# Two mixers of a fused transformer kernel: expert weights loaded by halves into places as they come free, two low halves on GpSimd

## The chip, the cores and the metric

The kernel runs on one core of a Trainium2 chip. The metric is the device time of one execution in microseconds; before the change it is 2076.36 us, the median of three runs (2074.45 to 2080.01).

## What is computed

256 tokens of 1024 channels in float32 go through two layers of a first model and two of a second. The part around the change is the first model:

```python
for layer in range(DEPTH):
    h = rms_norm(x, norm_mix_g[layer])
    if layer % 2 == 0:
        x = x + mixer_ab(h, ...)
    else:
        x = x + mixer_rglru(h, ...)
    h = rms_norm(x, norm_ffn_g[layer])
    x = x + hierarchical_moe(h, ...)
```

The recurrent mixer projects `h` to a gate and an input branch, runs a 4-tap convolution, two gates per head and a linear recurrence over the positions, and projects back:

```python
gate = gelu(gate); xr = causal_conv(xr, conv_w) + conv_b
r, i = sigmoid(xh @ w_a + b_a), sigmoid(xh @ w_x + b_x)
a = exp(LRU_C * r * log_sigmoid(lam)); b = sqrt(1 - a*a) * (i * xr)
hseq = associative_scan(a, b)
return (gate * hseq) @ w_out
```

The mixture of experts has 32 experts per layer, each with a gate, an up and a down matrix of 2 MB, and all 96 of them are loaded whatever the tokens choose. The second model (two layers of feed-forward, mixer, feed-forward) is not touched.

## The kernel before, in words

**Stages.** The program runs `ab`, `moe0`, `lru`, `moe1` and then six stages of the second model. Each engine has its own program, written in the order in which it is to run, and semaphores join them: `products` counts what TensorE has finished, `rounded` and `acted` ScalarE, `remainder` and `vec` VectorE, `pooled` GpSimd. SyncE issues all transfers in one queue; a wait in its program holds back every transfer behind it.

**Dense weights.** They come in chunks of 1 MB into six places (`dense_ring`). For most chunks ScalarE rounds each half of the chunk (`hi`, L1246) and VectorE forms the remainder (`lo`, L1673), and TensorE multiplies with both (L550 to L552). A chunk's place is free once its remainders are made. Chunks `("lru", 8)` and `("lru", 9)` are multiplied as they were loaded, in `whole_by_rows` (L785), and free their places when those products are done.

**Expert weights.** 96 matrices of 2 MB a layer are numbered in the order of their loading. They go to places made of other tiles: three in `expert_ring_a`, three in `expert_ring_b`, three that are two dense places each (`extra`, drawn from `EXTRA[l]`), the first 4096 columns of `work`, and `spare_place`. Four matrices are issued between the last dense chunks of a mixer (in `ab` and `lru`), the next ones as dense places, `work` and the places of the weight halves come free. `EXTRA` is ((2, 3), (4, 5), (0, 1)) in layer 0 and ((4, 5), (2, 3), (0, 1)) in layer 1. When the mixer's last product is done, `first_matrix`'s place is filled by quarters as the first gate products read it (L2490), and from then on each matrix waits for the last reader of its place (L2470).

**The end of the recurrent mixer.** ScalarE takes four roots (L1395), four Gelu (L1398), then rounds chunks `("lru", 10)` and `("lru", 11)` (L1246) and the four pairs of the mixer's output `gy` (L1404). VectorE runs `scan` (L1911, L1913) and `gated` (L1876) on four pairs of heads, with the remainders of chunks 10 and 11 (four L1673) between `gated(2)` and `scan(3)`, and then the remainders of `gy`. TensorE goes from the gate chunks `("lru", 4)` to `("lru", 7)` to `whole_by_rows`, whose three steps wait for `gy` 0 and 1, 2, and 3, then to chunks 10 and 11.

What SyncE does between a mixer's last chunk and the expert stage is the loop at L2575:

```python
for i, both in enumerate(EXTRA[l]):
    for d in both:
        old = [k for k in order[:last] if place_of[k] == d][-1]
        SP.wait_ge(products if old in AS_LOADED else remainder, old, 1)
    experts(l, n, n + 1)
```

Of the kernel before, what the change touches and what calls it, by code (L numbers as in the profile page):

```python
# [176 lines left out]
def build(nc, a, out, known):  # L177
# [195 lines left out]
    splits = set(halved)  # L373

# [158 lines left out]
    def pe_program(_):  # L533
# [36 lines left out]
        def tile_products(key, b, ready, x=h_halves, ks=range(KD), between=None):  # L570
            w = weights(key)
            for f in range(2):
                if f and between:
                    between()
                PE.wait_ge(remainder, key, f)
                for n, k in enumerate(ks):
                    PE.wait_ge(*ready(k))
                    ins = triple(bank[b][:, f * T:(f + 1) * T], [v[:, f, k, :] for v in w],
                                 [v[:, k, :] for v in x], n == 0, n == KD - 1)
                ins.then_inc(products.up(key, f), 1)  # L580
# [648 lines left out]
    def act_program(_):  # L1229
# [112 lines left out]
        def lru():  # L1342
# [50 lines left out]
            for g in range(4):  # L1393
                ACT.wait_ge(vec, "factor", g)
                S.activation(pair(hT, g), pair(hT, g), ACTF.Sqrt).then_inc(acted.up("root", g), 1)  # L1395
            for j in range(4):
                ACT.wait_ge(vec, "scaled_gate", j)
                S.activation(pair(lru_gate, j), pair(lru_gate, j), ACTF.Gelu_apprx_tanh).then_inc(acted.up("gelu", j), 1)  # L1398
            hi(("lru", 10))
# [269 lines left out]
    def dve_program(_):  # L1669
# [163 lines left out]
        def lru():  # L1833
# [89 lines left out]
            lo(("lru", 10))  # L1923
            lo(("lru", 11))
# [473 lines left out]
    def pool_program(_):  # L2398
# [27 lines left out]

        for s in ROUTED:
            first_sums(s)
# [5 lines left out]
    def sp_program(_):  # L2434
# [128 lines left out]
        done = RING  # L2563
        for l in range(2):
            last = order.index(("ab", 13) if l == 0 else ("lru", 11)) + 1
            for i, n in enumerate(range(done, last)):
# [8 lines left out]
            for i, both in enumerate(EXTRA[l]):  # L2575
                for d in both:
                    old = [k for k in order[:last] if place_of[k] == d][-1]
                    SP.wait_ge(products if old in AS_LOADED else remainder, old, 1)
                experts(l, n, n + 1)
                n += 1  # L2580
                if i == l:

                    if l == 0:
                        SP.wait_ge(remainder, "y", 3)
                    else:
                        SP.wait_ge(remainder, "gy", 3)
                        SP.wait_ge(products, ("lru", 9), 1)
                    experts(l, n, n + 1)
                    n += 1
# [83 lines left out]
```

## Time and profile before

| | |
|---|---|
| median of three runs | 2076.36 us |
| profiled execution, device time | 2074.32 us |
| its span, first to last instruction | 2072.4 us |
| TensorE busy | 1843.8 us (89%) |
| VectorE busy | 1014.7 us (49%) |
| ScalarE busy | 703.5 us (34%) |
| GpSimd busy | 39.2 us (2%) |
| transfers | 626.59 MB, mean 302 GB/s |
| granted TensorE clock, mean | 0.967 |

The profiled execution took 1.9 us more than its span and stands 2.0 us under the median of the runs. Times in the text count from the start of the span. The stages of the first model take the first half: `ab` to about 100 us, `moe0` to 531, `lru` to about 620, `moe1` to about 1060; the second model takes the rest. A transfer row gives the instant when SyncE issued it; the time to landing stands in another view.

### The profile page before, as it was taken

What the parts mean: (1) busy time and instruction counts of PE and PEld (TensorE: products, weight loads), DVE (VectorE), ACT (ScalarE), POOL (GpSimd) and SP (SyncE); (2) the same over time, 40 slices, a digit from 0 to 9 for tenths busy, and PEclk for the clock granted to TensorE, in tenths of its full rate; (3) what the DMA queues carried; (4) which work ended last, traced back from release to release, by engine and by line L of the source; (5) the groups of instructions that cost most, each with busy time, mean ns of one, the idle gap of its engine ahead of it and who ended that gap; (6) DMA issues with size and microseconds to landing.
All of it is one profiled execution on the core that took longest, in us unless ns stands there. A gap on an engine that the chain in (4) does not pass through costs nothing.

```text
span 2072.4 us, 31532 instructions
## 1 busy us (share of the span) xinstructions
PE 1843.8 (89%) x13948; PEld 1438.9 (69%) x13948; DVE 1014.7 (49%) x1434; ACT 703.5 (34%) x1049; POOL 39.2 (2%) x46
## 2 busy tenths in 40 slices
PE   9987776676998866677799999999999999999999
PEld 7944433344894433343478889998888888999888
DVE  5722110111672111011158777877777667787666
ACT  6310000000651000000055555655546445465553
POOL 0000000000000000000000003000000000300000
PEclk9999999989999999899899999999999999999999
DMA  9899999999979999999985554545555556445552
GB/s 397 338 415 429 430 430 431 430 429 425 407 323 419 430 430 429 430 431 430 426 326 194 192 207 174 182 170 185 184 204 193 190 183 216 175 160 183 186 195 88
DMA packets 64654, 626.59 MB, mean 302 GB/s; under 512 B 7168, under 2 KB 7296, under 8 KB 14464
## 3 DMA queue, kind: packets, MB, share of 16 engines
q1 hardware_dynamic: 64512, 624.50, 75.6%
q8 instruction: 113, 1.85, 0.3%
q14 instruction: 29, 0.24, 0.0%
HBM read 623.42 MB, written 1.05 MB: 301 GB/s over the span
## 4 chain that ended last, share of the span: by engine, by line
PE 72%; DMA 19%; DVE 4%; ACT 2%; SPq 2%; issue 1%; DVEq 0%; ACTq 0%
PE ps L606 14%; PE ps L609 7%; DMA dense_ring<-in_moe_w_down 7%; PE ps L869 7%; PE ps L550 6%; PE ps L552 6%; PE ps L551 6%; DMA expert_ring_a<-in_moe_w_down 5%; PE ps L860 5%; PE ps L1093 4%; PE ps L1072 4%; DMA work<-in_moe_w_down 3%; PE ps L849 3%; PE ps L885 3%; PE ps L1077 2%; PE ps L1097 2%
## 5 line engine op out<-in xcount | busy, mean ns | idle before, releaser
L1673 DVE TENSOR_TENSOR w_lo<-dense_ring,w_hi 128x1024 fp32r<-128x1024 f32 x398 | 468.9, 1222 | 54.8 <-ACT w_hi L1246 53.7
L1246 ACT CAST w_hi<-dense_ring 128x1024 fp32r<-128x1024 f32 x398 | 397.0, 1048 | 47.2 <-PE ps L552 26.1
L606 PE MATMUL ps<-h_both,w_hi 128*128 128x512 f32 x1344 | 337.3, 393 | 0.8 <-DVE work L2152 0.8
L606 PEld LDWEIGHTS ps<-h_both,w_hi 128*128 128x128 f32 x1344 | 241.8, 189 | 45.5 <-DVE work L2152 2.2
L2019 DVE TENSOR_TENSOR work<-work,ps 128x256 f32<-128x256 f32 x32 | 13.5, 421 | 484.4 <-ACT work L1437 484.4
L609 PEld LDWEIGHTS ps<-h_both,w_lo 128*128 128x128 f32 x1344 | 183.3, 190 | 13.1
L550 PE MATMUL ps<-h_both,w_hi 128*128 128x256 f32 x656 | 188.5, 287 | 0.4 <-DVE h_both L1679 0.3
L609 PE MATMUL ps<-h_both,w_lo 128*128 128x256 f32 x1344 | 187.4, 282 | 0.0
L552 PE MATMUL ps<-h_both,w_lo 128*128 128x256 f32 x656 | 185.6, 283 | 0.0
L551 PE MATMUL ps<-h_both,w_hi 128*128 128x256 f32 x656 | 185.6, 283 | 0.0
L1437 ACT ACTIVATE work<-ps 128x256 f32<-128x256 f32 x32 | 12.3, 384 | 484.6 <-PE ps L860 484.6
L860 PE MATMUL ps<-expert_ring_a,work 128*32 128x256 f32 x1216 | 114.6, 449 | 53.7 <-DMA expert_ring_a<-in_moe_w_up 29.2
L869 PE MATMUL ps<-dense_ring,work 128*32 128x512 f32 (+1 forms) x400 | 124.7, 559 | 16.3 <-DMA expert_ring_b<-in_moe_w_down 7.7
L550 PEld LDWEIGHTS ps<-h_both,w_hi 128*128 128x128 f32 x656 | 125.8, 192 | 1.9 <-DVE h_both L1679 0.8
L551 PEld LDWEIGHTS ps<-h_both,w_hi 128*128 128x128 f32 x656 | 125.8, 192 | 0.2
L552 PEld LDWEIGHTS ps<-h_both,w_lo 128*128 128x128 f32 x656 | 125.7, 192 | 0.0
L860 PEld LDWEIGHTS ps<-expert_ring_a,work 128*32 128x32 f32 x1216 | 61.2, 129 | 92.8 <-issue 74.2
L2152 DVE TENSOR_TENSOR work<-ps,work 128x512 f32<-128x512 f32 x87 | 60.1, 690 | 106.7 <-ACT work L1509 106.3
L860 PE MATMUL ps<-expert_ring_b,work 128*32 128x256 f32 x1088 | 88.1, 397 | 19.9 <-DMA expert_ring_b<-in_moe_w_gate 6.3
L869 PE MATMUL ps<-expert_ring_b,work 128*32 128x512 f32 (+1 forms) x288 | 92.1, 575 | 15.2 <-DMA expert_ring_b<-in_moe_w_down 9.3
L1509 ACT COPY work<-ps 128x512 f32<-128x512 f32 x87 | 50.9, 585 | 154.5 <-PE ps L609 154.1
L860 PE MATMUL ps<-dense_ring,work 128*32 128x256 f32 x992 | 99.3, 392 | 3.7 <-ACT work L1452 3.7
(319 smaller groups left out, 2852.1 us busy)
## 6 DMA issues: line engine op xcount, KB each, us to landing
dense_ring<-in_dense SPq DMA_DIRECT2D x207, 1024.0 KB, 4.9
expert_ring_b<-in_moe_w_up SPq DMA_DIRECT2D x20, 2048.0 KB, 39.9
expert_ring_a<-in_moe_w_gate SPq DMA_DIRECT2D x19, 2048.0 KB, 42.7
expert_ring_a<-in_moe_w_up SPq DMA_DIRECT2D x19, 2048.0 KB, 41.4
dense_ring<-in_moe_w_down SPq DMA_DIRECT2D x17, 2048.0 KB, 35.7
dense_ring<-in_moe_w_gate SPq DMA_DIRECT2D x17, 2048.0 KB, 39.9
expert_ring_b<-in_moe_w_down SPq DMA_DIRECT2D x14, 2048.0 KB, 44.8
dense_ring<-in_moe_w_up SPq DMA_DIRECT2D x14, 2048.0 KB, 40.0
```

The costliest lines, as they stand in the source:

```text
L550: mm(o, w[0], x[0], start=start, stop=False, **kw)
L551: mm(o, w[0], x[1], start=False, stop=False, **kw)
L552: return mm(o, w[1], x[0], start=False, stop=stop, **kw)
L606: mm(bank[b + f], w[0][:, f, k, :], h_pairs[:, k, :], start=k == 0, stop=False)
L609: ins = mm(bank[b + f][:, 0:T], w[1][:, f, k, :], h_halves[0][:, k, :], start=False, stop=k == KD - 1)
L849: ins = mm(bank[b][:, (k % 4) * P:(k % 4 + 1) * P], h_tok[:, tt * D + k * P:tt * D + (k + 1) * P], pick[:, tt * P:(tt + 1) * P], start=tt ...
L860: ins = mm(bank[2 + pr][c:c + CAP, m * half:(m + 1) * half], xs[:, k, (2 * pr + x) * CAP:(2 * pr + x + 1) * CAP], w[:, k, hf * half:(hf + ...
L869: return mm(bank[b][r0:r0 + CAP, cols], hidT[pr][:, c:c + CAP], w[:, parts, f, :], start=f == 0, stop=f == FE - 1)
L1072: mm(bank[4 + dt], w[0][:, f, dt * P:(dt + 1) * P], hid_pairs[:, 4 * j + f, :], start=j == f == 0, stop=False, skip_group_check=True)
L1093: mm(bank[E_BANK[s][c][f]], w[0][:, f, k, :], hid_pairs[:, r * KD + k, :], start=r == k == 0, stop=False, skip_group_check=True)
L1246: S.copy(half_of(key, f, 0), tile_of(slot(key), key, f)).then_inc(rounded.up(key, f), 1)
L1673: V.tensor_tensor(half_of(key, f, 1), tile_of(slot(key), key, f), half_of(key, f, 0).bitcast(F32), ALU.subtract).then_inc(remainder.up(key ...
```

## The change

In `lru`, ScalarE rounds chunk 10 ahead of the Gelu instead of behind it; the remainders of chunks 10 and 11 go from VectorE to GpSimd (`less_of`), and TensorE and SyncE wait for GpSimd there. Chunks 10 and 11 are loaded ahead of chunks 8 and 9. In both mixers some 2 MB matrices go out as two transfers of 1 MB, each as its half of the place is free: in layer 0 those of places (2, 3), of `work` and of places (4, 5); in layer 1 those of places (2, 3) and of `work`. The matrix of places (0, 1) stays whole in both.

```diff
--- before.py
+++ after.py
@@ -371,6 +371,7 @@
         held_before[key] = held_by.get(halves_of[key])
         held_by[halves_of[key]] = key
     splits = set(halved)
+    LESS_BY_POOL = [("lru", 10), ("lru", 11)]
@@ -572,7 +573,7 @@
             for f in range(2):
                 if f and between:
                     between()
-                PE.wait_ge(remainder, key, f)
+                PE.wait_ge(pooled if key in LESS_BY_POOL else remainder, key, f)
                 for n, k in enumerate(ks):
                     PE.wait_ge(*ready(k))
                     ins = triple(bank[b][:, f * T:(f + 1) * T], [v[:, f, k, :] for v in w],
@@ -1393,10 +1394,10 @@
             for g in range(4):
                 ACT.wait_ge(vec, "factor", g)
                 S.activation(pair(hT, g), pair(hT, g), ACTF.Sqrt).then_inc(acted.up("root", g), 1)
+            hi(("lru", 10))
             for j in range(4):
                 ACT.wait_ge(vec, "scaled_gate", j)
                 S.activation(pair(lru_gate, j), pair(lru_gate, j), ACTF.Gelu_apprx_tanh).then_inc(acted.up("gelu", j), 1)
-            hi(("lru", 10))
             hi(("lru", 11))
             for g in range(4):
                 ACT.wait_ge(vec, "gy", g)
@@ -1920,8 +1921,6 @@
             gated(1)
             scan(2)
             gated(2)
-            lo(("lru", 10))
-            lo(("lru", 11))
             scan(3)
             gated(3)
             for g in range(4):
@@ -2424,7 +2423,17 @@
             POOL.wait_ge(acted, "sq", s, 2)
             pool_seq(G.tensor_tensor(square_sum, square_sum, q[2], ALU.add), "ss", s)
+        def less_of(key):
+
+            for f in range(2):
+                POOL.wait_ge(rounded, key, f)
+                G.tensor_tensor(half_of(key, f, 1), tile_of(slot(key), key, f), half_of(key, f, 0).bitcast(F32),
+                                ALU.subtract).then_inc(pooled.up(key, f), 1)
+
         for s in ROUTED:
+            if s == "moe1":
+                for key in LESS_BY_POOL:
+                    less_of(key)
             first_sums(s)
         for s in LATER:
             if s[0] == "m":
@@ -2563,7 +2572,7 @@
         done = RING
         for l in range(2):
             last = order.index(("ab", 13) if l == 0 else ("lru", 11)) + 1
-            for i, n in enumerate(range(done, last)):
+            for i, n in enumerate(range(done, last) if l == 0 else [*range(done, last - 4), last - 2, last - 1, last - 4, last - 3]):
                 dense_load(n)
                 if i < 4:
@@ -2572,21 +2581,47 @@
                     experts(l, i, i + 1)
             done = last
             n = 4
-            for i, both in enumerate(EXTRA[l]):
-                for d in both:
-                    old = [k for k in order[:last] if place_of[k] == d][-1]
-                    SP.wait_ge(products if old in AS_LOADED else remainder, old, 1)
+            def emptied(d):
+
+                old = [k for k in order[:last] if place_of[k] == d][-1]
+                SP.wait_ge(products if old in AS_LOADED else pooled if old in LESS_BY_POOL else remainder, old, 1)
+
+            def by_halves(n, both, between=None):
+
+                for h, d in enumerate(both):
+                    emptied(d)
+                    piece(l, n, h, 2)
+                    if between and h == 0:
+                        between()
+
+            def late_work(n):
+
+                SP.wait_ge(vec, "scan", 7)
+                piece(l, n, 1, 2, last=0)
+
+            (first, second, third), w = EXTRA[l], n + 1 + l
+            if l == 0:
+                by_halves(n, first)
+                SP.wait_ge(products, "mixed")
+                piece(l, w, 1, 2, last=0)
+                emptied(second[0])
+                piece(l, n + 2, 0, 2)
+                SP.wait_ge(remainder, "y", 3)
+                piece(l, w, 0, 2, last=0)
+                emptied(second[1])
+                piece(l, n + 2, 1, 2)
+            else:
+                emptied(first[0])
+                emptied(first[1])
                 experts(l, n, n + 1)
-                n += 1
-                if i == l:
-
-                    if l == 0:
-                        SP.wait_ge(remainder, "y", 3)
-                    else:
-                        SP.wait_ge(remainder, "gy", 3)
-                        SP.wait_ge(products, ("lru", 9), 1)
-                    experts(l, n, n + 1)
-                    n += 1
+                by_halves(n + 1, second, lambda: late_work(w))
+                SP.wait_ge(remainder, "gy", 3)
+                SP.wait_ge(products, ("lru", 9), 1)
+                piece(l, w, 0, 2, last=0)
+            emptied(third[0])
+            emptied(third[1])
+            experts(l, n + 3, n + 4)
+            n += 4
             for i, key in enumerate(OUT_CHUNKS[l]):
                 SP.wait_ge(products, key, 1)
                 experts(l, n, n + 1)
```

**SyncE's queue at the end of the `ab` mixer.** The rows begin with the last four dense chunks; `work` is the matrix in the work tile, and the `expert_ring_b` rows go to the places of the weight halves. Before:

```order
L2461 DMA dense_ring<-in_dense 128x2048 [waits remainder] x4
L2470 DMA dense_ring<-in_moe_w_down 128x4096 [waits remainder]
L2470 DMA work<-in_moe_w_down 128x4096 [waits remainder]
L2470 DMA dense_ring<-in_moe_w_gate 128x4096 [waits remainder] x2
L2470 DMA expert_ring_b<-in_moe_w_up 128x4096 [waits products] x2
```

With the change:

```order
L2470 DMA dense_ring<-in_dense 128x2048 [waits remainder] x4
L2499 DMA dense_ring<-in_moe_w_down 128x2048 [waits remainder] x2
L2499 DMA work<-in_moe_w_down 128x2048 [waits products]
L2499 DMA dense_ring<-in_moe_w_gate 128x2048 [waits remainder]
L2499 DMA work<-in_moe_w_down 128x2048 [waits remainder]
L2499 DMA dense_ring<-in_moe_w_gate 128x2048 [waits remainder]
L2479 DMA dense_ring<-in_moe_w_gate 128x4096 [waits remainder]
L2479 DMA expert_ring_b<-in_moe_w_up 128x4096 [waits products] x2
```

Three matrices became six halves with waits of their own; the fourth, of places (0, 1), stands whole behind them as it did.

**SyncE's queue at the end of the `lru` mixer.** Before, from the load of chunk 8 on:

```order
L2461 DMA dense_ring<-in_dense 128x2048 [waits products]
L2461 DMA dense_ring<-in_dense 128x2048
L2461 DMA dense_ring<-in_dense 128x2048 [waits remainder] x2
L2470 DMA dense_ring<-in_moe_w_down 128x4096 [waits remainder] x2
L2470 DMA work<-in_moe_w_gate 128x4096 [waits products,remainder]
L2470 DMA dense_ring<-in_moe_w_gate 128x4096
```

With the change:

```order
L2470 DMA dense_ring<-in_dense 128x2048 [waits remainder] x2
L2470 DMA dense_ring<-in_dense 128x2048 [waits products]
L2470 DMA dense_ring<-in_dense 128x2048
L2479 DMA dense_ring<-in_moe_w_down 128x4096 [waits remainder]
L2499 DMA dense_ring<-in_moe_w_down 128x2048 [waits pooled]
L2499 DMA work<-in_moe_w_gate 128x2048 [waits vec]
L2499 DMA dense_ring<-in_moe_w_down 128x2048 [waits pooled]
L2499 DMA work<-in_moe_w_gate 128x2048 [waits products,remainder]
L2479 DMA dense_ring<-in_moe_w_gate 128x4096
```

Chunks 10 and 11 now stand ahead of 8 and 9, one of the two `in_moe_w_down` matrices and the `work` matrix are halves, and the halves of the first wait for GpSimd.

**ScalarE at the same place.** `hT` rows are the roots, `work` rows the Gelu, `w_hi_67` and `w_hi_69` the rounded halves of chunks 10 and 11. Before:

```order
L1395 ACTIVATE hT<-hT 128x512 [waits vec] x4
L1398 ACT_TABLE_LOAD
L1398 ACTIVATE work<-work 128x512 x2
L1398 ACTIVATE work<-work 128x512 [waits vec] x2
L1246 CAST w_hi_67<-dense_ring 128x1024 [waits products,dense2_loaded]
L1246 CAST w_hi_67<-dense_ring 128x1024 [waits products]
```

With the change:

```order
L1396 ACTIVATE hT<-hT 128x512 [waits vec] x4
L1247 CAST w_hi_67<-dense_ring 128x1024 [waits products,dense2_loaded]
L1247 CAST w_hi_67<-dense_ring 128x1024 [waits products]
L1400 ACT_TABLE_LOAD
L1400 ACTIVATE work<-work 128x512 x2
L1400 ACTIVATE work<-work 128x512 [waits vec] x2
```

The two casts of chunk 10 moved from behind the four Gelu to a place ahead of their table load.

## Rows read from the trace of the kernel before

**Rows 1.** Stretches: us, each engine's busy time (instructions), granted clock, DMA share, GB/s.

```profile
63.00:112.00 49.00, 46.35 (x397) 43.00 (x396) 31.43 (x75) 17.84 (x30) 2.58 (x2) 1.00 0.85 331
112.00:529.00 417.00, 308.57 (x2965) 168.40 (x2964) 54.43 (x131) 20.01 (x43) 0.00 (x0) 0.92 1.01 428
574.00:635.00 61.00, 57.78 (x446) 52.26 (x448) 41.66 (x91) 32.73 (x59) 2.58 (x2) 1.00 0.82 334
635.00:1049.00 414.00, 308.73 (x2943) 163.98 (x2933) 49.61 (x103) 18.70 (x40) 0.00 (x0) 0.91 1.01 429
```

**Rows 2.** The same view, the dips of the DMA share.

```profile
111.00:114.00 3.00, 3.00 (x46) 1.99 (x42) 0.00 (x0) 1.32 (x3) 0.00 (x0) 1.00 0.85 251
574.00:580.00 6.00, 6.00 (x46) 5.79 (x45) 5.83 (x9) 5.97 (x13) 0.00 (x0) 1.00 0.12 34
594.00:600.00 6.00, 6.00 (x30) 5.18 (x28) 5.96 (x7) 2.62 (x5) 0.00 (x0) 1.00 0.33 87
633.00:635.00 2.00, 2.00 (x26) 1.54 (x30) 0.00 (x0) 0.93 (x3) 0.00 (x0) 1.00 0.78 240
```

**Rows 3.** Timeline of SyncE's queue, `ab` and `moe0`: issue us, us, line, transfer.

```profile
65.08 0.33 SPq L2470 DMA_DIRECT2D dense_ring<-in_moe_w_down  x1
...
85.98 0.33 SPq L2470 DMA_DIRECT2D dense_ring<-in_moe_w_gate  x1
...
118.22 0.33 SPq L2470 DMA_DIRECT2D expert_ring_a<-in_moe_w_gate  x1
```

**Rows 4.** Timeline of SyncE's queue, `lru` and `moe1`.

```profile
578.42 2.03 SPq L2461 DMA_DIRECT2D dense_ring<-in_dense  x4
...
598.55 0.33 SPq L2470 DMA_DIRECT2D dense_ring<-in_moe_w_down  x1
...
639.61 0.33 SPq L2470 DMA_DIRECT2D expert_ring_a<-in_moe_w_gate  x1
```

**Rows 5.** DMA issues at 85.98, 118.22, 598.55, 639.61: KB, us from issue to landing.

```profile
dense_ring<-in_moe_w_gate SPq DMA_DIRECT2D x1, 2048.0 KB, 9.7
...
expert_ring_a<-in_moe_w_gate SPq DMA_DIRECT2D x1, 2048.0 KB, 9.4
...
dense_ring<-in_moe_w_down SPq DMA_DIRECT2D x1, 2048.0 KB, 8.0
...
expert_ring_a<-in_moe_w_gate SPq DMA_DIRECT2D x1, 2048.0 KB, 10.5
```

**Rows 6.** Timeline of TensorE, `whole_by_rows`: start, us, line, [idle before, releaser].

```profile
589.73 10.55 PE L785 MATMUL ps<-work,dense_ring 128*128 128x256 f32 x48
601.23 3.72 PE L785 MATMUL ps<-work,dense_ring 128*128 128x256 f32 x16 [0.95 <-DVE work L1876]
```

**Rows 7.** Timeline of ScalarE at the roots and the Gelu.

```profile
584.40 2.19 ACT L1395 ACTIVATE hT<-hT 128x512 f32<-128x512 f32 x4
586.61 1.28 ACT L1398 ACT_TABLE_LOAD   x1
587.90 1.67 ACT L1398 ACTIVATE work<-work 128x512 f32<-128x512 f32 x3
...
591.20 1.03 ACT L1246 CAST w_hi<-dense_ring 128x1024 fp32r<-128x1024 f32 x1
```

**Rows 8.** Timeline of VectorE at the scans, the products and the four remainders.

```profile
587.68 1.27 DVE L1913 TENSOR_TENSOR_SCAN work<-work 128x256 f32<-128x256 f32 x2
588.87 0.67 DVE L1876 TENSOR_TENSOR work<-work 128x512 f32<-128x512 f32 x1
...
591.14 0.69 DVE L1911 TENSOR_TENSOR work<-work,hT 128x512 f32<-128x512 f32 x1
...
593.85 4.63 DVE L1673 TENSOR_TENSOR w_lo<-dense_ring,w_hi 128x1024 fp32r<-128x1024 f32 x4
```

**Rows 9.** Timelines of GpSimd and VectorE where both work, in `m0` and `ab`.

```profile
1275.02 1.89 POOL L2411 TENSOR_TENSOR scratch<-scratch 128x1024 f32<-128x1024 f32 x1 [23.76 <-DVE scratch L2340]
...
1275.10 3.17 DVE L2265 TENSOR_TENSOR scratch<-scratch,work 128x1280 f32<-128x1280 f32 x1
...
87.25 1.29 POOL L2423 TENSOR_TENSOR work<-work 128x512 f32<-128x512 f32 x1 [86.82 <-ACT work L1252]
```

**Rows 10.** Stretches of `moe0`, columns as in group 1: TensorE idle, then the clock.

```profile
222.70:226.20 3.50, 0.00 (x1) 0.01 (x1) 0.00 (x0) 0.00 (x0) 0.00 (x0) 1.00 1.02 431
...
227.50:230.90 3.40, 3.40 (x38) 2.17 (x32) 0.00 (x0) 0.00 (x0) 0.00 (x0) 0.50 1.00 429
```

## The prediction, made before the changed kernel ran

> **What bounds the kernel now.** I read the stretches first. During both expert stages the DMA share is 1.01 at 428 and 429 GB/s, with TensorE busy for three quarters of the time: the transfers set the pace there [rows 1]. Around the mixers' ends the share is 0.85 over 49 us and 0.82 over 61 us, holes of about 7 and 11 us [rows 1]. So the change aims at 18 us. The question is whether a byte that lands earlier in a hole brings the end nearer.
>
> It does only if the queue never runs dry later for another reason. The dips answer that: after the holes, as the experts start, the share falls again to 0.85 at 111 to 114 us and 0.78 at 633 to 635 us [rows 2]. There the next transfers, quarters into the first place, wait for TensorE's first gate products (L2490). Everything ahead of them has the same bytes in both kernels. A stream that comes there earlier waits there longer. What counts is when TensorE gets there, and how much queue the first transfers behind that point find.
>
> That slack is read from the times to landing. A 2 MB transfer issued into an empty queue takes 8.0 us [rows 4, 5]. The one at 118.22 took 9.4, so in layer 0 the stream can gain at most 1.4 us; the one at 639.61 took 10.5, so in layer 1 it can gain, or TensorE can lose, 2.5 us before the end moves the other way [rows 3 to 5]. From the second or third issue on the queue grows and TensorE's lead is absorbed, and the stream is then unbroken to the end of the stage [rows 1].
>
> Last, at the end of `lru` TensorE is nearly full: `whole_by_rows` starts at 589.73 as its chunks end, and idles only 0.95 us, for the last `gy` [rows 6].
>
> **Layer 0: halves alone.** The first halves go earlier than 65.08 us, others fill parts of the hole. But the matrix of places (0, 1) stays whole, still behind the remainder of chunk 13, at 85.98 [rows 3]. All bytes ahead of it are sent by then in either kernel, so the hole is moved, not filled. One thing is left: that transfer took 9.7 us because it met the tail of the one ahead, against 8.0 with nothing ahead [rows 5], so it may land up to 1.7 us earlier. The cap behind it is 1.4. Bounds 0 and -1.4; I take **-1.0 us**, as the cap is only just below what the stream can bring. No other engine's program changes in this stage. The split costs three more issues of SyncE, 0.33 us each as the rows show, while it waits anyway: nothing.
>
> **Layer 1: the order of loads.** Chunks 10 and 11 no longer wait for the gate products behind chunk 8, which came at 578.42 [rows 4]. They fill some 5 us of the hole at 574 to 580 [rows 2] and are there long before ScalarE can take them. Chunks 8 and 9 are issued at the same time as before. The halves behind them wait for GpSimd, for `scan(3)` and for the last products of chunk 9; the dip of 594 to 600 [rows 2] shrinks but doesn't vanish. Behind the new wait for `scan(3)` stands the second half of places (2, 3), ready up to 3 us earlier; only the stream waits for it, and the expert stage reads that matrix late. By itself this brings the stream 2 us or more earlier to the point at 633, where it can use the 2.5 us of slack as far as TensorE is not later.
>
> **Layer 1: TensorE's path.** Here something is lost. The roots end at 586.6; the Gelu's table load and the first Gelu come next, from 586.61 and 587.90 [rows 7]. With the change two casts of chunk 10, about 1.0 us each [rows 7], stand between. They end at 588.6, the table load of 1.28 at 589.9, the first Gelu (a third of 1.67) at 590.5. Before, the first product (L1876) ran at 588.87, behind the scans [rows 8], in time for TensorE's 589.73. Now it cannot start before 590.5, takes 0.67, and TensorE starts at 591.3, 1.5 us late. Of that the later idle of 0.95 [rows 6] gives back most, since `gy` 3 comes earlier without the four remainders of 4.63 us [rows 8]. TensorE alone is **+0.5 us** late.
>
> Then GpSimd. The trace has its adds in `m0`: while one of 128x1024 ran for 1.89 us from 1275.02, a VectorE operation on two SBUF inputs of 128x1280 that started 0.08 later took 3.17 us [rows 9]. The remainder of 128x1024 takes 4.63/4, so 1.2 [rows 8], and 1280 columns should take some 1.5 by that (an estimate): VectorE stood still until GpSimd was done. The remainder of chunk 10's first half is ready to start at 587.6, in the middle of the second pair of scans [rows 8]. GpSimd takes its turn behind one scan at 588.3 and ends at 590.2; the other scan of 0.64 ends at 590.9; GpSimd's second half at 592.8; only then the product, to 593.5. TensorE starts at 593.6 instead of 589.73, and its first step (32 of 48 instructions in 10.55 us, 7.0) ends at 600.6. The third and fourth pair of heads meet chunk 11's two remainders the same way. Behind that product VectorE scales the last gate chunk (0.7, as any of its 512 columns [rows 8]), the fourth Gelu ends at 594.8 and the casts of chunk 11 at 595.8 and 596.8; GpSimd works to 598.0 and 600.5 between two scans, `gy` 2 is ready at 601.2, `gy` 3 at 603.9. The second step runs from 601.2 to 604.7, the third of 3.72 to 608.4. Before, it ended at 604.95: **+3.5 us**. Chunks 10 and 11 follow unchanged, their remainders made by then.
>
> The duration is the open cost. The two nearest rows give 1.89 (same operation, same size, contiguous) and, doubled from 1.29 at half the size, 2.6 [rows 9]; the new one reads its first input in pieces and writes rounded values. Each of four operations stands once on this path, so Δ = 3.5 + 4 x (p - 1.9): 6.3 at 2.6. I take 1.9, the row of the same size.
>
> The Trainium skill's page GPSIMD Engine Reference (Performance versus the Vector engine) has 4497 ns for an add of 2048 columns, half of which, as an estimate, is 2.25 us. The row says 1.89 for the whole; by the page the sum would be 1.4 us higher.
>
> **The sum.** Layer 0 -1.0; layer 1 +3.5 less the slack of 2.5, so +1.0; together 0.0 us against the 2074.32 us of the profiled execution, which stands 2.0 under the median. On the median's level I forecast **2076.4 us**: no change that can be measured. (0.3%, 6.2 us, is about what a measurement of this kernel can tell from none.)
>
> **The rivals.** *No contention (0.20).* If scans and products run beside GpSimd, TensorE is 0.5 late, the stream gains 2.0 in layer 1 and up to 1.4 in layer 0: 2073.0. For it: no row shows a scan beside GpSimd. Against: the 3.17 us [rows 9].
>
> *GpSimd longer than 1.9 us (0.20): slower.* At 2.6 it costs 2.8 more, 2079.2, and from 3.45 us per half on the kernel is slower by over 0.3% (half of this case). TensorE's idle ahead of `whole_by_rows`, 3.8 us, can add to it: after 3.5 us without work the granted clock was 0.50 for 3.4 us [rows 10], which is the 1.2 GHz level, so up to 1.7 us of work lost. With all of it and no gain in layer 0: 2081.9. For it: strided input, rounded output, the 1.29. Against: the 1.89.
>
> *The holes pay in full (0.10): faster.* If the stream never waited for TensorE at 111 and 633, filling all 18 us would give 2058, half of them 2067. For it: the share of 1.01 right behind [rows 1]. Against: the dips [rows 2], and the whole matrix at 85.98.
>
> *The change doesn't do what it says* is in part my forecast: in layer 0 the place that decides is not halved.
>
> **How the numbers follow.** My case has 0.50. Faster by over 0.3% is nine tenths of the third rival, 0.09; slower by over 0.3% half of the second, 0.10; the rest 0.81. The lower end, 2072.5, takes in the first rival (2073.0); the upper, 2081.5, nearly all of the second up to its own bound; outside are the third rival and the second's tail.
>
> **What would show it.** Right: in layer 0 the hole sits ahead of 86 us with its size kept; TensorE's L785 starts 2 to 5 us after chunk 7's last product; VectorE's scans near 588 and 596 take about 2 us longer; GpSimd's four operations last about 1.9 us; the DMA share dips deeper than 0.78 as `moe1` starts; the transfer behind it lands about 8 us after issue. The first rival would show scans of 0.6 us and L785 at 591.3, the second GpSimd rows of 2.6 us or more. I am wrong in kind if the stream reaches the first quarters without a dip, or if the end moves by more than TensorE's delay and the two slacks allow.

## The result, and the profile after

| | us, median | runs | ratio to before, 95% interval |
|---|---|---|---|
| before, beside it | 2075.51 | 17 | |
| changed kernel | 2080.14 (2078.98 to 2082.39) | 17 | 1.0023 [1.0016, 1.0030] |

The change costs 4.6 us. That is inside the forecast's range and under the 0.3% of the forecast's classes, but it can be told from nothing, and the forecast said 0.0. The profiled span grew by 5.3 us, from 2072.4 to 2077.7. Lines after L371 stand one further down in the new file: L785 is L786, `scan` L1912 and L1914, `gated` L1877, the Gelu L1400; GpSimd's remainders are L2430.

**TensorE, `lru`.** The answer to [rows 6], the timeline of TensorE in the changed kernel:

```profile
595.19 15.74 PE L786 MATMUL ps<-work,dense_ring 128*128 128x256 f32 x64 [4.14 <-DVE work L1877]
```

The first products of `lru` (L800 here, L799 before) start at 536.0 here and at 534.8 before. Counted from them, `whole_by_rows` began 54.9 us and ended 70.2 us into `lru`; now it is 59.2 and 75.0. TensorE ends 4.8 us late, having waited 4.14 us for VectorE's first product.

**VectorE and GpSimd there.** The answers to [rows 8] and [rows 9], timelines of the changed kernel, VectorE first:

```profile
586.96 1.27 DVE L1914 TENSOR_TENSOR_SCAN work<-work 128x256 f32<-128x256 f32 x2
...
588.85 5.61 DVE L1914 TENSOR_TENSOR_SCAN work<-work 128x256 f32<-128x256 f32 x2
594.39 0.66 DVE L1877 TENSOR_TENSOR work<-work 128x512 f32<-128x512 f32 x1
...
596.88 3.39 DVE L1914 TENSOR_TENSOR_SCAN work<-work 128x256 f32<-128x256 f32 x2
600.38 2.59 DVE L1877 TENSOR_TENSOR work<-work 128x512 f32<-128x512 f32 x1
```

```profile
588.83 5.08 POOL L2430 TENSOR_TENSOR w_lo<-dense_ring,w_hi 128x1024 fp32r<-128x1024 f32 x2 [495.78 <-ACT w_hi L1247]
597.33 5.10 POOL L2430 TENSOR_TENSOR w_lo<-dense_ring,w_hi 128x1024 fp32r<-128x1024 f32 x2 [3.41 <-ACT w_hi L1247]
```

Two scans that take 1.27 us by themselves take 5.61 beside GpSimd's first pair, and again 3.39 beside its second, with a product of 2.59 instead of 0.66. The excess is 4.34 + 2.12 + 1.93 = 8.4 us for four GpSimd operations, 2.1 us each.

**ScalarE**, the answer to [rows 7]:

```profile
587.65 1.98 ACT L1247 CAST w_hi<-dense_ring 128x1024 fp32r<-128x1024 f32 x2
589.65 1.28 ACT L1400 ACT_TABLE_LOAD   x1
590.95 1.67 ACT L1400 ACTIVATE work<-work 128x512 f32<-128x512 f32 x3
```

The two casts stand ahead of the table load, as the forecast had it; three Gelu are done at 592.6, 1.8 us before the first product can use them. The casts are not what the product waits for here.

**Stretches** of before, and of the changed kernel (columns as in [rows 1]). In `lru` both sets are of equal length and begin equally long after the stage's start, so the two sides of a row can be multiplied out and compared:

```profile
58.00:80.00 22.00, 21.62 (x178) 21.11 (x177) 19.84 (x31) 9.07 (x12) 0.00 (x0) 1.00 0.69 262
80.00:96.00 16.00, 16.00 (x137) 16.00 (x136) 7.03 (x12) 3.88 (x5) 2.58 (x2) 1.00 1.00 406
96.00:118.00 22.00, 19.73 (x231) 14.50 (x229) 9.28 (x42) 8.40 (x18) 0.00 (x0) 1.00 0.96 366
...
574.00:595.00 21.00, 21.00 (x152) 20.17 (x151) 20.09 (x30) 19.79 (x34) 0.00 (x0) 1.00 0.74 306
595.00:620.00 25.00, 24.05 (x171) 22.67 (x170) 13.59 (x24) 6.25 (x11) 2.58 (x2) 1.00 0.80 315
620.00:650.00 30.00, 26.18 (x277) 15.07 (x278) 8.82 (x41) 8.06 (x17) 0.00 (x0) 1.00 1.00 411
```

```profile
58.00:80.00 22.00, 21.63 (x178) 21.12 (x177) 19.84 (x31) 9.08 (x12) 0.00 (x0) 1.00 0.92 359
80.00:96.00 16.00, 16.00 (x137) 16.00 (x136) 7.03 (x12) 3.88 (x5) 2.59 (x2) 1.00 0.75 274
96.00:118.00 22.00, 21.08 (x230) 15.58 (x229) 9.29 (x42) 8.40 (x18) 0.00 (x0) 0.92 0.97 366
...
575.20:596.20 21.00, 16.86 (x130) 16.37 (x130) 20.62 (x25) 17.81 (x31) 5.08 (x2) 0.99 0.81 319
596.20:621.20 25.00, 25.00 (x150) 22.90 (x150) 15.53 (x22) 7.65 (x12) 7.68 (x4) 0.94 0.67 260
621.20:651.20 30.00, 27.90 (x262) 20.38 (x263) 10.14 (x44) 8.57 (x18) 0.00 (x0) 0.89 0.96 371
...
626.60:633.40 6.80, 6.58 (x29) 5.81 (x30) 4.26 (x20) 1.53 (x5) 0.00 (x0) 0.50 0.98 413
...
638.00:641.00 3.00, 3.00 (x34) 2.30 (x33) 1.20 (x6) 0.37 (x1) 0.00 (x0) 1.00 0.61 175
```

Layer 0: from 58 to 80 us the halves send (359 - 262) GB/s x 22 us = 2.13 MB more than before; from 80 to 96 they send (406 - 274) x 16 = 2.11 MB less; from 96 to 118 the rate is the same. The lead of 5 us is gone when the expert stage begins. Layer 1: 21 us with 0.27 MB more, then 25 us with 1.38 MB less, then 30 us with 1.20 MB less. The stream is 2.3 MB behind, 5.4 us at the 429 GB/s of the expert stage [rows 1]. The dip as `moe1` starts is 0.61 over 3 us; it was 0.78 over 2 [rows 2]. The stretch at 626.60 stands apart for its granted clock of 0.50; the experiments come back to it.

**The transfers' times to landing**, at 86.00, 118.23 and 646.78, the answers to [rows 5] (9.7, 9.4, 10.5):

```profile
dense_ring<-in_moe_w_gate SPq DMA_DIRECT2D x1, 2048.0 KB, 8.0
...
expert_ring_a<-in_moe_w_gate SPq DMA_DIRECT2D x1, 2048.0 KB, 10.4
...
expert_ring_a<-in_moe_w_gate SPq DMA_DIRECT2D x1, 2048.0 KB, 7.9
```

From one profile it isn't plain what layer 0 did: `lru` starts 1.2 us later than before. Layer 1, from the first of `lru`'s first products to the last of the second model's, in `f10` (L800 again), takes 532.7 us instead of 528.6: +4.1.

### The profile page after: what moved, and what is told of

Read it like the earlier page. It is cut to its first block, busy times and chain, and to the rows that moved or that the text cites. A ratio compares the mean times of both kernels' runs of the same rounds, so it can differ in the third digit from the quotient of the medians.

```text
span 2077.7 us, 31531 instructions
## 1 busy us (share of the span) xinstructions
PE 1854.7 (89%) x13944; PEld 1445.1 (70%) x13948; DVE 1018.5 (49%) x1430; ACT 703.5 (34%) x1049; POOL 49.4 (2%) x50
## 4 chain that ended last, share of the span: by engine, by line
PE 72%; DMA 19%; DVE 5%; SPq 2%; ACT 2%; issue 1%; DVEq 0%; ACTq 0%
PE ps L607 14%; PE ps L610 7%; PE ps L870 7%; DMA dense_ring<-in_moe_w_down 7%; PE ps L551 5%; PE ps L553 5%; PE ps L552 5%; DMA expert_ring_a<-in_moe_w_down 5%; PE ps L861 5%; PE ps L1094 4%; PE ps L1073 4%; DMA work<-in_moe_w_down 3%; PE ps L850 3%; PE ps L886 3%; PE ps L1078 2%; PE ps L1098 2%
```

## The experiments

The theory was: layer 1's loss is GpSimd holding VectorE up. The rivals: the casts ahead of the Gelu, the new order of transfers, GpSimd's late remainders; and in layer 0, that halves cost or gain something. All were timed beside the kernel before; "layer 1" is the length from `lru`'s first products to `f10`'s, as above, in one profile each. Medians scatter by about 1 us; where they and the ratio differ, the ratio with its interval is the one to read. Diffs are against the changed kernel unless another is named.

| kernel | time less before's, medians | ratio, 95% interval | layer 1, less 528.6 us |
|---|---|---|---|
| changed kernel | +4.6 | 1.0023 [1.0016, 1.0030] | +4.1 |
| layer0_only | +1.0 | 1.0001 [0.9992, 1.0010] | +0.2 |
| layer1_only | +5.4 | 1.0024 [1.0015, 1.0033] | +4.8 |
| no_pool | +0.5 | 1.0000 [0.9991, 1.0009] | +1.5 |
| no_pool_cast_back | +0.2 | 0.9998 [0.9989, 1.0007] | -0.7 |
| pool_cast_back | +6.3 | 1.0029 [1.0018, 1.0041] | +4.5 |
| layer0_all_halves | +0.4 | 1.0000 [0.9991, 1.0009] | +0.2 |
| late_low | -1.0 | 0.9995 [0.9986, 1.0004] | -1.5 |
| pool_alone | +0.8 | 1.0005 [0.9996, 1.0014] | +1.0 |
| late_low_all_halves | -1.1 | 0.9996 [0.9987, 1.0005] | -0.5 |

### Layer 0's halves alone

```diff
-    LESS_BY_POOL = [("lru", 10), ("lru", 11)]
+    LESS_BY_POOL = []
...
-                by_halves(n + 1, second, lambda: late_work(w))
+                emptied(second[0])
+                emptied(second[1])
+                experts(l, n + 1, n + 2)
                 SP.wait_ge(remainder, "gy", 3)
                 SP.wait_ge(products, ("lru", 9), 1)
-                piece(l, w, 0, 2, last=0)
+                experts(l, w, w + 1)
```

The order of the chunks, the casts and the remainders are before's too.

> Layer 0's halves alone, layer 1 as before. Theory A (each instant at which the queue is empty costs a slow restart, and the halves make more of them): the transfer issued near 118.2 us lands 0.6 to 1.4 us later than before's 127.64, and the time is 0.6 to 1.4 us over before's. Rival, the forecast's step: the transfer of places (0, 1) lands sooner after its issue, the stream gains, time 0.5 to 1.4 us under before's. Second rival: what was seen of layer 0 in one profile was scatter; no difference within 0.4 us.

Measured: 1.0001 [0.9992, 1.0010]. Neither the forecast's -1.0 nor theory A's +1.0 shows, though both are inside the interval. The transfer issued at 117.9 landed after 9.9 us, at 127.8 and so 0.2 later than before's; before had 9.4. But the kernel below that has before's layer 0 shows 10.1 there, and its `lru` starts at 535.6, 0.8 later than before's; the seven timed kernels with these halves start `lru` between 534.7 and 536.6. What the changed kernel's profile showed of layer 0, +1.2 us, is within that scatter. The second rival, no difference, fits best; the interval is too wide to prove it.

### Layer 1 alone

```diff
-                by_halves(n, first)
...
-                piece(l, n + 2, 1, 2)
+                emptied(first[0])
+                emptied(first[1])
+                experts(l, n, n + 1)
+                SP.wait_ge(remainder, "y", 3)
+                experts(l, w, w + 1)
+                emptied(second[0])
+                emptied(second[1])
+                experts(l, n + 2, n + 3)
```

> The whole change of layer 1, layer 0 as before. Theory: GpSimd's remainders hold up VectorE's scans and products, TensorE reaches the first quarters 4.8 to 7 us late and 2.5 us of it is absorbed by the queue: 2.3 to 4.2 us over before's time. Rival (the loss seen in layer 1 is half from the granted clock of that one profile): 1.0 to 2.0 us over. With layer0_only the two differences should add up to the whole change's, about 4.6 us.

Measured: +5.4 us, 1.0024. With `layer0_only` the ratios give 0.2 + 5.0 us against 4.8 for the whole change: as far as can be told, all of the loss is in layer 1. It lies above what was expected. TensorE reached the first quarters 6.7 us late in its profile, inside the expected 4.8 to 7, but 1.9 us of that was absorbed (6.7 came through as 4.8), not 2.5.

### Without GpSimd, and with the cast back: four kernels of one square

Cast ahead of the Gelu or behind it, remainders on GpSimd or on VectorE. The fourth corner, both as changed, is the changed kernel.

`no_pool`, against the changed kernel:

```diff
-    LESS_BY_POOL = [("lru", 10), ("lru", 11)]
+    LESS_BY_POOL = []
...
             gated(2)
+            lo(("lru", 10))
+            lo(("lru", 11))
             scan(3)
```

`pool_cast_back` has the following alone, `no_pool_cast_back` both:

```diff
-            hi(("lru", 10))
             for j in range(4):
...
+            hi(("lru", 10))
             hi(("lru", 11))
```

> The whole change, but the remainders of chunks 10 and 11 are VectorE's again, between gated(2) and scan(3); the casts of chunk 10 stay ahead of the Gelu. Theory (GpSimd holds VectorE up): scans back to 0.64 us, whole_by_rows starts 1.5 us later than before and ends 0 to 1.5 us later than before, layer 1 gains 0 to 2 us, layer 0 loses about 1: 1 us under to 1 us over before's time. Rival (the casts ahead of the Gelu, or the new order of transfers, make the loss): stays 3 to 5 us over before's time.

> Only SyncE's program is changed in both layers: halves and the new order of chunks; casts and remainders as before. Theory: TensorE as in before in both layers, layer 1's stream gains up to its slack of 2.5 us, layer 0 loses about 1: 0 to 1.5 us under before's time, and 0.3 to 1.5 us under no_pool. Rival (the casts' place costs nothing): the same as no_pool within 0.3 us. Rival (the order of transfers itself is the loss): over before's time by 2 us or more.

> The whole change, but chunk 10 is rounded behind the Gelu again, as before; its remainders stay on GpSimd. Theory (each GpSimd operation of two inputs holds VectorE for 2.1 to 2.4 us): the first two pairs of scans are free, so whole_by_rows starts within 0.5 us of before's place; the four GpSimd operations alternate with the products and scans of the third and fourth pair, whole_by_rows ends 1 to 4 us later than before, and the time is 0.5 to 3 us over before's. Rival (the loss is the order of the casts, not GpSimd): time within 0.5 us of no_pool's, that is within 1 us of before's. Rival (the places freed late by GpSimd are the loss, not VectorE): 4 us or more over before's.

Measured: with the remainders on VectorE, +0.5 and +0.2 us; on GpSimd, +4.6 and +6.3. GpSimd is worth 4 to 6 us whichever way the casts stand, and the loss goes when GpSimd goes. Part of that comes by way of TensorE's clock, as the next profile shows. With the remainders on VectorE, the casts' place is worth 0.3 us, which can't be told from nothing. TensorE of `no_pool`, its timeline:

```profile
592.49 10.60 PE L786 MATMUL ps<-work,dense_ring 128*128 128x256 f32 x48 [1.39 <-DVE work L1877]
603.55 3.72 PE L786 MATMUL ps<-work,dense_ring 128*128 128x256 f32 x16 [0.46 <-DVE work L1877]
```

With `lru` starting at 536.0, `whole_by_rows` starts 1.6 us late by the casts (forecast 1.5) and ends 1.1 late, as half of the later idle of 0.95 is left.

`pool_cast_back` lost more than the theory expected of it. VectorE, GpSimd and TensorE there, three timelines, and a stretch with TensorE's clock:

```profile
591.81 3.42 DVE L1914 TENSOR_TENSOR_SCAN work<-work 128x256 f32<-128x256 f32 x2
595.34 2.59 DVE L1877 TENSOR_TENSOR work<-work 128x512 f32<-128x512 f32 x1
597.85 2.83 DVE L1912 TENSOR_TENSOR work<-work,hT 128x512 f32<-128x512 f32 x1
600.72 3.30 DVE L1914 TENSOR_TENSOR_SCAN work<-work 128x256 f32<-128x256 f32 x2
```

```profile
592.32 10.57 POOL L2430 TENSOR_TENSOR w_lo<-dense_ring,w_hi 128x1024 fp32r<-128x1024 f32 x4 [499.48 <-ACT w_hi L1247]
```

```profile
589.69 7.10 PE L786 MATMUL ps<-work,dense_ring 128*128 128x256 f32 x32
597.98 3.72 PE L786 MATMUL ps<-work,dense_ring 128*128 128x256 f32 x16 [1.20 <-DVE work L1877]
604.87 5.39 PE L786 MATMUL ps<-work,dense_ring 128*128 128x256 f32 x16 [3.17 <-DVE work L1877]
```

```profile
605.00:608.00 3.00, 3.00 (x7) 2.39 (x8) 2.22 (x4) 1.95 (x3) 0.00 (x0) 0.50 0.99 314
```

Scan, product, product, scan: each of the four takes its turn behind one GpSimd operation. `whole_by_rows` starts on time (54.9 us into `lru`) and ends 5.4 us late. Of this, 1.7 us is the last step, which took 5.39 us instead of 3.72 at a granted clock of 0.50, behind TensorE's idle of 3.17; without it the end would be 3.7 late, as the theory had it. Such a fall stands right behind the idle before `whole_by_rows`, or inside it, in the three kernels that idle there over 3 us (3.17 here, 4.14 in the changed kernel, 4.15 in `layer1_only`), and in none that idles 1.4 or less. That points to the idle as the cause; no run changed the idle alone. The expectation's third rival, that the places freed late are the loss, got the size of the time right, so that one needed a run of its own.

### GpSimd where VectorE is idle

First the remainders of chunks 10 and 11 on VectorE behind the last product (`late_low`), then chunk 11's given to GpSimd behind everything that VectorE does for `gy` (`pool_alone`).

`late_low`, from `no_pool_cast_back`:

```diff
-            lo(("lru", 10))
-            lo(("lru", 11))
             scan(3)
             gated(3)
+            lo(("lru", 10))
+            lo(("lru", 11))
...
-                by_halves(n + 1, second, lambda: late_work(w))
+                late_work(w)
+                by_halves(n + 1, second)
```

`pool_alone`, from `late_low`:

```diff
-    LESS_BY_POOL = []
+    LESS_BY_POOL = [("lru", 11)]
...
-            lo(("lru", 11))
...
+                POOL.wait_ge(remainder, "gy", 3)
```

> As no_pool_cast_back (only SyncE's program changed), and VectorE makes the remainders of chunks 10 and 11 behind scan(3) and gated(3) instead of ahead of them; SyncE issues the late half of the work tile ahead of the halves of places (2, 3). Theory (TensorE's arrival at the first quarters sets the end of layer 1): whole_by_rows loses its idle of 0.95 us, everything behind comes 0.5 to 1 us earlier, time 0.5 to 1.5 us under no_pool_cast_back's. Rival (the chunks' places come free 2.6 us later, and that is late next): the same or over no_pool_cast_back's.

> As late_low, but chunk 11's two remainders are GpSimd's, and GpSimd waits for the last remainder of gy, so that it works while VectorE has nothing or little to do. Theory (the loss is VectorE held up at the scans and products, nothing else of GpSimd's): an operation alone lasts 2.1 to 2.3 us, the scans keep 0.7 us, TensorE ends whole_by_rows as in late_low, and the time is within 1.5 us of late_low's, though GpSimd needs almost twice VectorE's time. Rival (remainders that come late from GpSimd are the loss, for TensorE and for the places): 3 us or more over late_low's. For the length: the forecast took 1.9 us, its rival 2.6.

Measured: `late_low` -1.0 us, `pool_alone` +0.8. TensorE of `late_low` no longer idles in `whole_by_rows`; it ends 68.9 us into `lru`, 1.2 us sooner than before, in both kernels:

```profile
590.48 14.01 PE L786 MATMUL ps<-work,dense_ring 128*128 128x256 f32 x64
```

`pool_alone` is 1.8 us above `late_low` in the medians, just over the theory's 1.5 and under the rival's 3, with half of GpSimd's work moved. SyncE gets the second place of (2, 3) at 606.5 instead of 602.0, so late remainders may cost something, but the two intervals overlap. As the loss of 4.6 us they are refuted: chunk 11's last remainder is done 71.4 us into `lru` here and 66.5 in the changed kernel, so that place comes free 5 us later here, and the half of chunk 10's place is issued at 64.1 instead of 58.0; yet the time is 0.8 over before's.

In layer 1 the two profiles differ by 2.5 us. Part of that is not GpSimd's. From the end of `whole_by_rows` to the first quarters, a stretch of `late_low` and two of `pool_alone`:

```profile
604.49:630.43 25.94, 23.67 (x206) 21.53 (x206) 12.86 (x51) 7.90 (x16) 2.58 (x2) 1.00 1.00 408
```

```profile
604.04:631.17 27.13, 26.80 (x207) 24.41 (x206) 13.15 (x44) 7.14 (x15) 5.07 (x4) 0.87 0.88 363
619.60:626.30 6.70, 6.70 (x30) 5.93 (x31) 3.95 (x19) 1.27 (x4) 0.00 (x0) 0.50 1.02 433
```

With 6.7 us at a granted clock of 0.50, TensorE reaches the quarters 1.2 us later. `late_low_all_halves`, whose layer 1 is `late_low`'s, has the same stretch at 0.50 in its profile and the same 1.2. Beside it `pool_alone` is 1.5 us longer in layer 1 and 1.9 in the medians.

GpSimd and VectorE of `pool_alone`:

```profile
601.75 4.77 POOL L2431 TENSOR_TENSOR w_lo<-dense_ring,w_hi 128x1024 fp32r<-128x1024 f32 x2 [508.87 <-DVE h_both L1680]
```

```profile
602.35 0.69 DVE L1711 SCALAR_TENSOR_TENSOR xT<-ps,xT 128x512 f32<-128x512 f32 x1 [0.74 <-PE ps L786]
603.08 3.59 DVE L1724 TENSOR_SCALAR hT<-xT,small 128x256 f32<-128x256 f32 x2
606.59 0.68 DVE L1711 SCALAR_TENSOR_TENSOR xT<-ps,xT 128x512 f32<-128x512 f32 x1
607.31 0.62 DVE L1724 TENSOR_SCALAR hT<-xT,small 128x256 f32<-128x256 f32 x2
```

The first of the two operations has no scan to wait for and lasts 2.35 us (601.75 to 604.10; the pair's row is 4.77). So GpSimd's own time was between the forecast's 1.9 and its rival's 2.6. An operation on PSUM and one SBUF tile (L1711) took 0.69 us in the middle of it, as it does alone; two `tensor_scalar` from SBUF to SBUF (L1724) took 3.59 instead of 0.62.

### What of a GpSimd operation holds VectorE up

GpSimd's part of `pool_one_input`, which is made from `no_pool`; VectorE also waits for the copy or the fill before it makes the remainder of that half.

```diff
+                for key in BESIDE:
+                    for f in range(2):
+                        POOL.wait_ge(rounded, key, f)
+                        if f == 0:
+                            ins = G.tensor_copy(half_of(key, f, 1), half_of(key, f, 0).bitcast(F32))
+                        else:
+                            ins = G.memset(half_of(key, f, 1).bitcast(F32), 0.0)
+                        ins.then_inc(pooled.up(key, f), 1)
```

> As no_pool, and GpSimd additionally writes the place of each remainder of chunks 10 and 11 before VectorE does: a copy (one input) into the first half, a fill (no input) into the second, each 128x1024, at the place where the changed kernel has its subtractions. Theory (only GpSimd's operations with two SBUF inputs hold VectorE up): scans beside the copies and fills take 0.64 to 0.8 us. Rival (any GpSimd operation on SBUF holds VectorE): scans beside them take 1.2 us or more, up to GpSimd's own duration.

VectorE, then GpSimd (timed once, 2077.84 us):

```profile
588.73 2.14 DVE L1917 TENSOR_TENSOR_SCAN work<-work 128x256 f32<-128x256 f32 x2
...
594.02 2.06 DVE L1917 TENSOR_TENSOR_SCAN work<-work 128x256 f32<-128x256 f32 x2
596.19 0.69 DVE L1880 TENSOR_TENSOR work<-work 128x512 f32<-128x512 f32 x1
```

```profile
588.71 1.04 POOL L2444 CAST w_lo<-w_hi 128x1024 fp32r<-128x1024 f32 x1 [495.81 <-ACT w_hi L1248]
589.69 0.95 POOL L2446 MEMSET w_lo<- 128x1024 f32 x1
594.45 1.09 POOL L2444 CAST w_lo<-w_hi 128x1024 fp32r<-128x1024 f32 x1 [3.81 <-ACT w_hi L1248]
595.49 0.95 POOL L2446 MEMSET w_lo<- 128x1024 f32 x1
```

Each expectation held for one of the two. A copy, with one input, holds the scan that meets it until it is done: the pair of scans takes 0.87 and 0.79 us more than 1.27. A fill, with none, does not: the scan and the product beside the fills (from 589.69 and 595.49) take 0.66 and 0.69. In two places of each kind, the operation that reads SBUF holds VectorE and the one that reads nothing doesn't. The copy also rounds its output, which the fill doesn't, so reading is not parted from rounding by these runs alone. The Trainium skill's page SBUF — State Buffer (SBUF: two separate sides) has this rule: the shared pair of ports is an exclusive lock for a whole instruction, and a VectorE operation with two SBUF inputs needs it only against a GpSimd operation that reads SBUF. The scans, the copies, the fills and L1711 agree with it.

### The place that was left whole in layer 0, and the two together

`layer0_all_halves`, from `layer0_only`; `late_low_all_halves` has the same edit from `late_low`.

```diff
+            if l == 0:
+                by_halves(n + 3, third)
+            else:
-            emptied(third[0])
-            emptied(third[1])
-            experts(l, n + 3, n + 4)
+                emptied(third[0])
+                emptied(third[1])
+                experts(l, n + 3, n + 4)
```

> As layer0_only, with the matrix of places (0, 1) by halves too, the first behind the remainder of chunk 12 (near 80.8 us) instead of behind that of chunk 13 (near 85.7). Theory (bytes that come early only move the next gap: the next issues near 90.2 and 96.9 wait for TensorE as before): a lead of about 1 MB over layer0_only at 88 us, none by 96 us, time within 0.5 us of layer0_only's and of before's. Rival (the forecast's reason: the undivided places (0, 1) keep the gain away): the lead lasts to 110 us, and the time is 0.5 to 1.4 us under before's.

> late_low and layer0_all_halves together, the version meant to beat both kernels. Theory: layer 0 gains nothing by halves, layer 1 about 1 us: 0.5 to 1.5 us under before's time, within 0.5 us of late_low's. Rival (the two gains add up since layer 0's lead is carried on): 1.5 to 3 us under before's.

Stretches of `layer0_all_halves`:

```profile
58.00:80.00 22.00, 21.63 (x178) 21.14 (x177) 19.84 (x31) 8.91 (x12) 0.00 (x0) 1.00 0.92 364
80.00:96.00 16.00, 16.00 (x137) 16.00 (x136) 6.86 (x12) 3.88 (x5) 2.59 (x2) 1.00 0.85 309
96.00:118.00 22.00, 19.71 (x229) 14.32 (x227) 9.30 (x42) 8.40 (x18) 0.00 (x0) 1.00 0.92 346
```

Its lead at 96 us is 2.24 - 1.55 = 0.69 MB, not zero as the theory said, so the whole matrix of places (0, 1) did keep something back. But from 96 to 118 it sends 0.44 MB less, which leaves 0.25, and the time can't be told from before's: 1.0000 [0.9991, 1.0009]. Here the lead in bytes was worn off at the later waits for TensorE. Together with `late_low`, as its theory had it: -1.1 us, 0.9996 [0.9987, 1.0005]. The two best kernels stand some 5 to 6 us under the changed one, and neither can be told from before. They were not shown to beat it.

## Why the prediction was right, and where it was wrong

**Time, range, class.** 2076.4 forecast, 2080.14 measured, 3.7 us higher; range and class held. "No change that can be measured" did not hold. Against before, timed beside it, the difference is 4.6 us where the forecast had 0.0; 0.9 us of that is hidden in the 3.7, as before's median came out at 2075.51 and not at 2076.36. In the profile, layer 1 has +4.1 for the forecast's +1.0: 1.3 us by which TensorE ended `whole_by_rows` later than forecast, 1.2 us that it lost from there to the first quarters at a granted clock of 0.50 (last section), which the sum does not have, and 0.6 us by which less was absorbed. The gain of 1.0 in layer 0 that didn't come brings this to 4.1; the other 0.5 lies between one profile and the medians. All these misses have the same sign, and the range held by the room that it left for the second rival, not by the sum.

**Layer 0, "-1.0 us": this step failed.** The transfer of places (0, 1) took 8.0 us instead of 9.7, exactly as forecast, and nothing came of it. The step read a time to landing as the stream's position. Before, this transfer took longer because it shared the engines with the tail of the one ahead, whose bytes were landing meanwhile; with the change those bytes had landed sooner and the engines then stood still (a share of 0.75 from 80 to 96 us, where before had 1.00). In bytes the two kernels are level by 96 us and still level at 118 (the stretches above). "The hole is moved, not filled" was right, and then the term should have been 0. Timed, it is 0.2 us with an interval of about 2 us on each side, so it is the bytes, not the time, that speak against the -1.0.

**Layer 1, TensorE "+3.5": right in kind, the size off in the GpSimd term.** The alternation came where it was forecast, in the second pair of scans, then the third. The forecast took p = 1.9 us and Δ = 3.5 + 4 x (p - 1.9). Measured p is 2.1 us of hold (2.35 for an operation alone, in `pool_alone`), which gives 4.3; TensorE came 4.8 late. The trace shows a stretch at a granted clock of 0.50, behind TensorE's idle of 4.14 us, which the second rival had named:

```profile
595.90:599.30 3.40, 3.40 (x9) 2.66 (x8) 3.37 (x4) 3.33 (x5) 1.98 (x1) 0.50 0.64 246
```

At 1.00 TensorE would have waited for the third pair's product, which was done at 603.0, and ended near 610.1 instead of 610.9 (an estimate from the rows): some 0.8 us are the clock's and 4.0 GpSimd's. The row of 1.89 was of the same size, but of other operands. Half of the 4497 ns of the Trainium skill's page GPSIMD Engine Reference (Performance versus the Vector engine), the prediction's estimate of 2.25, was nearer to the 2.35 than that row.

**Layer 1, "less the slack of 2.5": this step failed, for the same reason as in layer 0.** The transfer behind the quarters landed after 7.9 us instead of 10.5, so the time to landing gave up its whole 2.5 us, as forecast. The stream had not been carried over it. The first quarters were issued at 638.07, 6.0 us later in the stage than before's 630.89; of that, 1.1 MB, 2.6 us, was already missing at 621, as SyncE had waited for GpSimd, for `scan(3)` and for the products behind it, and 2.3 MB, 5.4 us, at 651. By the end of the stage 4.1 us were left in this profile. So 6.0 late came through as 4.1, in `layer1_only` 6.7 as 4.8, and in `pool_cast_back` 5.4 as 4.5: 1 to 2 us are absorbed, not 2.5; in `no_pool` 1.1 late came through as 1.5, none. These are single profiles, so a few tenths mean little.

**The order of loads.** Chunks 10 and 11 filled the first hole and the half of (2, 3) went earlier, as forecast. What was expected of it, "2 us or more earlier to the point at 633", did not last: `no_pool_cast_back`, which has SyncE's changes alone, is at +0.2 us timed and -0.7 in its profile.

**The rivals.** No contention: refuted by the scans. GpSimd longer than 1.9: half right; 2.1 of hold, not 2.6. Its fall of the clock came, at some 0.8 us of its 1.7. The rest of the missing time was the 1.2 us ahead of the quarters, the slack and layer 0's term. The holes pay in full: refuted, in layer 0 even with every place halved.

## What to carry to other kernels

Before work goes to GpSimd, look at what VectorE does at that moment: each GpSimd operation here that read SBUF stopped the VectorE operations with two SBUF inputs that met it until it was done (and `tensor_scalar` from SBUF to SBUF too), so an operation of 2.1 us "on an idle engine" cost the path 2.1 us, where VectorE needed 1.2 for it. The engine that waits can lose more: behind idles of over 3 us TensorE went on at half its clock. To judge whether filling a hole in a transfer stream pays, sum the bytes sent up to the next points where the stream waits for compute, and ask whether the lead is still there behind the last of them; a single transfer's time to landing doesn't tell, as it is shorter whenever the transfer runs alone. What sets the end of such a stage is when compute reaches the point that releases the transfers, so take work off that path first: moving two chunks' remainders behind the last product took 1.2 us off it, though the time, 1.0 us under before's, can't be told from before's.

## What the runs showed of the hardware

- A `tensor_tensor_scan` is held up like the two-input products: a pair of scans took 5.61 us instead of 1.27, and one copy by GpSimd of 1.04 us added 0.87 to a pair.
- GpSimd's subtract of 128x1024 to a rounded output took 2.35 us alone, against 1.89 for its add of the same size in `m0`.
- The granted clock fell to 0.50, the 1.2 GHz level, in the changed kernel from 626.6 to 633.4, some 16 us behind the end of `whole_by_rows`, with TensorE busy throughout the 7 us before. The same stretch of 6.5 to 7 us stands in five profiles: the changed kernel, `layer1_only`, `pool_alone`, and both kernels with every place of layer 0 halved. In these TensorE took 27.1 us from the end of `whole_by_rows` to the first quarters; in the six where the clock kept 1.00 it took 25.9, and in `layer0_only`, with some 3 us at 0.50, 26.2. `layer0_all_halves` has it with a layer 1 that is before's, so the changes in layer 1 are not needed for it. Why the clock fell there was not found.
